# A context block's deferred norm steps moved from the third to the fourth key block of a hybrid diffusion backbone

**Profiler page.** The page is one execution under the profiler, slowest core; times in us unless marked ns, Lnnn a source line. Parts: engine busy times, 40 slices in busy tenths (PEclk is TensorE's granted clock), DMA queues, the critical chain, the costliest instruction groups (busy, mean ns, idle before and its releaser), DMA issues.

```text
span 2506.3 us, 39672 instructions; the slowest of 8 cores (2495.0 to 2506.3 us)
## 1 busy us (share of the span) xinstructions
PE 2358.2 (94%) x13368; PEld 1179.3 (47%) x13368; DVE 1110.6 (44%) x1653; ACT 1327.7 (53%) x1800; POOL 180.4 (7%) x258
## 2 busy tenths in 40 slices
PE   4979999999999999798799999999999999999997
PEld 1345555555555554544233333333345555555544
DVE  3513536642024412667265576676545531034213
ACT  1623457432135524557699999999966431133222
POOL 1000000000000000334200000000000000000000
PEclk9999999999999999899899999999999999999998
DMA  9563554773336641721322000001045553447522
GB/s 185 135 122 50 112 112 140 164 179 61 58 63 159 133 104 51 179 76 45 70 50 36 1 1 1 1 1 34 2 142 169 118 143 60 76 93 171 112 47 101
DMA packets 105361, 222.89 MB, mean 89 GB/s; under 512 B 15824, under 2 KB 38704, under 8 KB 104784
## 3 DMA queue, kind: packets, MB, share of 16 engines
q0 software_dynamic: 28640, 109.77, 25.7%
q1 hardware_dynamic: 76528, 110.58, 13.7%
HBM read 278.07 MB, written 43.06 MB: 128 GB/s over the span
## 4 chain that ended last, share of the span: by engine, by line
PE 82%; DVE 7%; ACT 4%; issue 4%; DMA 3%; SPq 0%; POOL 0%; DVEq 0%; ACTq 0%; POOLq 0%
PE psum L807 28%; PE psum L1153 10%; PE psum L1171 9%; PE psum L765 8%; PE psum L828 8%; PE psum L747 4%; PE psum L706 3%; PE psum L904 2%; DVE ntmp L2012 2%; PE psum L1095 2%; PE psum L884 2%; PE psum L915 1%; DMA xblk<-x 1%; PE psum L946 1%; DVE tpost L1578 1%
## 5 line engine op out<-in xcount | busy, mean ns | idle before, releaser
L807 PE MATMUL psum<-HB,wgu 128*128 128x512 bf16 (+2 forms) x4224 | 773.1, 343 | 0.0
L1549 ACT ACTIVATE pT<-psum 128x1024 bf16<-128x1024 f32 (+1 forms) x608 | 561.7, 999 | 48.7 <-PE psum L1153 44.7
L807 PEld LDWEIGHTS psum<-HB,wgu 128*128 128x128 bf16 x4224 | 407.7, 97 | 351.3
L1666 DVE SCALAR_TENSOR_TENSOR actb<-psum,fbias,tmpf 128x512 bf16<-128x512 f32 (+1 forms) x264 | 174.5, 661 | 595.4 <-PE psum L807 502.7
L1309 ACT ACTIVATE tmpf<-psum,fbias 128x512 f32<-128x512 f32 (+1 forms) x264 | 160.5, 614 | 335.9 <-PE psum L807 294.1
L2012 DVE RECIPROCAL ntmp<-psum 64x512 f32<-64x512 f32 x80 | 268.4, 3355 | 152.8 <-PE psum L1171 138.1
L765 PE MATMUL psum<-actb,wdb 128*128 128x512 bf16 (+1 forms) x1056 | 195.3, 344 | 0.0
L828 PE MATMUL psum<-actb,wdb 128*128 128x512 bf16 (+1 forms) x1056 | 190.7, 344 | 0.0
L1171 PE MATMUL psum<-pT,VG 128*128 128x512 bf16 (+1 forms) x608 | 178.4, 375 | 4.1 <-DVE QG L2023 4.1
L1153 PE MATMUL psum<-QG,KG 128*128 128x512 bf16 (+1 forms) x608 | 178.3, 375 | 4.2 <-ACT pT L1549 2.8
L1171 PE MATMUL psum<-pT,VM 128*128 128x512 bf16 (+1 forms) x608 | 177.5, 373 | 4.2 <-DVE HB L2023 3.9
(11 more groups left out here) (255 smaller groups left out, 2290.7 us busy)
## 6 DMA issues: line engine op xcount, KB each, us to landing
wgu<-wgu POOLq DMA_DIRECT2D x88, 512.0 KB, 6.5
x_scr<-xblk SPq DMA_DIRECT2D x12, 2048.0 KB, 8.4
xblk<-x_scr SPq DMA_DIRECT2D x12, 2048.0 KB, 12.0
wdb<-wdn POOLq DMA_DIRECT2D x32, 704.0 KB, 8.1
xblk<-x SPq DMA_DIRECT2D x9, 2048.0 KB, 11.6
awby<-ada_w POOLq DMA_DIRECT2D x16, 512.0 KB, 5.2
y<-xblk SPq DMA_DIRECT2D x4, 2048.0 KB, 9.7
awb<-ada_w POOLq DMA_DIRECT2D x13, 512.0 KB, 23.5
```

The source lines that it names most:

```text
L807: i = pe.matmul(ps[b][:, :m], wgu[s][:, kc, half * 128:(half + 1) * 128], HB[gi][:, kc, lt:lt + m], start=(kc == 0), stop=(kc == 7))
L1549: act.activation(pT[u % 4][:, :, :n], psum[:, b:b + 2, :n], AF.Exp, scale=0.125 if HEADS[j][0] == "g" else 96.0 ** -0.5).then_inc(*pe_x.in ...
L1666: dve.scalar_tensor_tensor(actb[:, hc, lt:lt + n], p[:, :n], fbias[:, hc, 1, v:v + 1], tmpf[t_i % 4][:, :n], ALU.add, ALU.mult).then_inc(* ...
```

**Timings so far.**

- median of 3 runs: 2504.87 us (2504.41 to 2668.02)
- the profiled execution's own time: 2507.85 us
- its span, slowest core (2): 2506.3 us
- spans of the 8 cores: 2495.0 to 2506.3 us
- PE busy: 2358.2 us (94%)
- ACT busy: 1327.7 us (53%)
- DVE busy: 1110.6 us (44%)
- POOL busy: 180.4 us (7%)
- key stage's last blocks on core 2: context 2048 starts on PE at 1052.37 us, latent 1024 at 1063.89 us, latent 1536 at 1076.00 us; the query stage starts at 1091.83 us

**Computes.**

```python
for l in range(DEPTH):
    hp = _modulate(_rmsnorm(xp, norm_pre[l, 0]), mp[:, 0], mp[:, 1])     # context
    hs = _modulate(_rmsnorm(xs, norm_pre[l, 0]), ms[:, 0], ms[:, 1])     # latent
    if l % 2 == 0:  op, os_ = _conv_mixers(hp, ...), _conv_mixers(hs, ...)
    else:
        qc, kc, vc, qm, ckv, kr = _attn_project(hp, *pargs, None)
        ...      # keys, values, latent keys; context and latent; then both attentions
    xp = xp + mp[:, 2][:, None, :] * _rmsnorm(op, norm_post[l, 0])
    xs = xs + ms[:, 2][:, None, :] * _rmsnorm(os_, norm_post[l, 0])
    fp = _modulate(_rmsnorm(xp, norm_pre[l, 1]), mp[:, 3], mp[:, 4])
    fs = _modulate(_rmsnorm(xs, norm_pre[l, 1]), ms[:, 3], ms[:, 4])
    xp = xp + mp[:, 5][:, None, :] * _rmsnorm(_swiglu(fp, ...), norm_post[l, 1])
    xs = xs + ms[:, 5][:, None, :] * _rmsnorm(_swiglu(fs, ...), norm_post[l, 1])

def _rmsnorm(x, g):
    return x * rsqrt(mean(x * x, axis=-1) + NORM_EPS) * g
def _modulate(h, shift, scale):
    return h * (1.0 + scale[:, None, :]) + shift[:, None, :]
```

**Patch.** In the plan of the last context block the second rstd (r1) goes from tick 27 to 29, the eight scalings (pre) from ticks 30 to 33 to ticks 44 to 47, and the eight shifts (mod) from ticks 31 to 34 to 46 to 49. The three drains go from key block 3 to key block 5. The plan is used in both layers; in layer 1 the norm after the last feed-forward has no pre, mod or second rstd.

```diff
-CLOSE_CTX = dict(start=0, mm0=(0, 0, 0, 2), r0=4, post=_even(8, n=8), sq1=(12, 14, 16, 18), mm1=(20, 22, 24, 26), r1=27,
-                 pre=_even(30, n=8, per=2), mod=_even(31, n=8, per=2))
+CLOSE_CTX = dict(start=0, mm0=(0, 0, 0, 2), r0=4, post=_even(8, n=8), sq1=(12, 14, 16, 18), mm1=(20, 22, 24, 26), r1=29,
+                 pre=_even(44, n=8, per=2), mod=_even(46, n=8, per=2))
...
         for bi, (gt, grp, lt, n, v) in enumerate(ATT_BLOCKS):      # TensorE, ScalarE and VectorE
-            if bi == 3:
+            if bi == 5:
                 side.drain()
```

**Estimate beforehand.** TensorE was taken to bound the kernel almost everywhere, except in key block 2. Wait 5.99 us plus slow matmuls 2.76 make 8.75, less 0.5 delay, about 8.3 us saved: 2496.6 us, 8 times in 10 between 2490 and 2503.5.

**After the run.** New time over old: 0.9975, so close to no change.

| | before | after |
|---|---|---|
| median of 15 runs | 2505.98 us (2504.41 to 2799.97) | 2502.82 us (2497.72 to 2880.03) |
| ratio, after to before | | 0.9975, 95% interval 0.9966 to 0.9985 |
| profiled execution, its own time | 2507.85 us | 2499.38 us |
| its span on the slowest core | 2506.3 us (core 2) | 2497.8 us (core 6) |
| mean of its eight spans | 2500.2 us | 2493.1 us |

In some executions one die runs at a lower clock and takes longer, whatever the kernel: seven of the 15 after did, so that their median is the longest of the other eight times (2497.7 to 2502.8 us, middle 2499.5), while the ratio leaves such runs out, as do the mean spans given with the experiments, which are taken over runs in which every core had a clock of 0.975 or more. The ratio says 0.9975 x 2506, which is 6.3 us less, with an interval of 3.8 to 8.5 us. That is well under 2%, but clear of the noise.

A forecast was written before the change was run, and what follows sets the result against it.

The forecast's parts named there:

- the clock's term: Key block 2, 16 matmuls behind TensorE's wait: without the pause they run in 3.62 us instead of 6.38, saving 2.76 us.
- the room on VectorE in the next block: Key block 3: VectorE idles 6.39 us before its first rotary product, so the eight scalings, 3.3 us, fit.
- Main cause: Key block 2: TensorE's 5.99 us wait for ScalarE's rstd step, queued behind block 2304's eight shifts, goes nearly whole.
- a delay of 0.5 us: Key block 3: shifts come between ScalarE's steps, ending about when key statistics are summed; 0.5 us allowed for delaying block 4.
- The second rstd's later tick: Last context block's norm: issuing the second rstd two ticks later costs nothing.
- The way to the other side: Key block 3: spread shifts bring back the 5.99 us wait, 2.76 us of slow matmuls and some 2 us; about 2507 us.

**Why the prediction was right, and where it was off.**

The forecast was 2496.6 us, 8.3 us less than before, and 2490 to 2503.5 us as its range; measured were 6.3 us less (3.8 to 8.5). The cause that it named held. Of its steps, the clock's term was a little too large, and one reading was wrong, the room on VectorE in the next block. The median of 2502.8 us is 6 us above the forecast and only 0.7 us inside the range; it is the longest of eight times between 2497.7 and 2502.8 us, so where it fell in the range is in part luck.

**Main cause.** The forecast was that TensorE's wait in key block 2 goes nearly whole, because it comes from a norm's shifts in ScalarE's queue. In key block 2, a context block of only 256 tokens, TensorE stood still for 5.99 us ahead of the statistics matmul. It waited for ScalarE's rstd step, which stood in ScalarE's queue behind eight shifts of another block's norm, which in turn waited for eight scalings on VectorE. TensorE needs that step not for its result: the step reads `ps[5]` in PSUM, which the statistics matmul writes next. The key's square, which the matmul does need, stood in the same queue and was ready only at 1060.56 us; so with another part of PSUM for that matmul about 3 us of the wait would have stayed, an estimate from these times that no run tests. The change puts both groups one block later, and the wait is gone on all eight cores. With the norm kept out of that block but 5.7 us of activations that nobody reads put on ScalarE ahead of the rstd step, the wait came back with 5.43 to 5.84 us, and the stretch from the start of key block 2 to the start of the query stage took 40.00 us, as before (39.74; 31.47 after the change). So it was the order of ScalarE's queue that cost the time, not the amount of work: ScalarE's busy time is 1327.7 us before and 1328.2 us after. The Trainium skill, "Perfetto Trace Analysis", Tensor Engine Instruction, says that the queues of ScalarE and VectorE are strictly first in, first out; the trace agrees, on core 2 before the rstd starts at 1062.93 us, 0.4 us behind the last shift, with one small copy between them, although its input had been there since 1056.8 us.

**The second term, the clock, was there but a little smaller.** The forecast gave the 16 slow matmuls behind the pause 2.76 us, from one core. They took 5.56 to 6.38 us on the six cores whose trace holds all 16, and 3.62 us after, so 1.9 to 2.8 us; the core read for the forecast was the one with the most. With the pause filled by 24 matmuls whose results nobody reads, and the norm left in its place, key block 3 fell from 11.69 to 9.34 us, 2.35 us. The granted clock shows it. Core 2 before, stretches in key blocks 2 and 3 (PE, PEld, DVE, ACT, POOL busy; granted clock; DMA share; GB/s):

```profile
1052.40:1057.60 5.20, 4.88 (x51) 4.12 (x49) 3.49 (x6) 2.48 (x6) 2.82 (x2) 0.99 0.97 224
1057.70:1063.60 5.90, 0.00 (x0) 0.00 (x0) 3.92 (x10) 4.62 (x12) 1.86 (x3) 0.92 0.49 174
1063.70:1066.00 2.30, 2.30 (x7) 0.80 (x8) 1.78 (x6) 1.10 (x3) 0.00 (x0) 0.50 0.28 94
1066.00:1070.00 4.00, 4.00 (x12) 1.53 (x11) 1.38 (x6) 0.60 (x1) 1.03 (x2) 0.56 0.87 262
1070.20:1076.00 5.80, 5.80 (x53) 3.54 (x51) 1.96 (x3) 2.51 (x4) 0.00 (x0) 1.00 0.42 153
```

The pause in the second line (no matmul at all) is followed by 0.50 and 0.56 of full clock, that is 1.2 GHz for most of 6 us, and then 1.00 again, 2.4 GHz. After the change the same matmuls have 1.00:

```profile
1050.00:1053.40 3.40, 3.40 (x17) 1.48 (x16) 3.16 (x9) 1.54 (x4) 1.60 (x3) 1.00 0.92 263
```

The Trainium skill, "TensorE: Matmul & The Clock Gate", Part 1, gives 426.7 ns from start to start of a 512-wide matmul at the low clock and 215.7 ns at the high one. The trace agrees: at the high clock 16 of them go by in 3.45 us, 216 ns each, and behind the pause nine take 4.00 us where two take 1.01, so seven in 2.99 us, 427 ns each.

**The steps cost little in the next, 512-wide block, but not for the reason given.** Forecast was a delay of 0.5 us there. Against the 9.34 us of that block when nothing of the norm is in it and the clock is full, it takes 9.68 us with the norm: 0.34 us; key block 4 takes 9.34 us in both. The forecast let the eight scalings (3.3 us) fit into the 6.39 us in which VectorE stood idle ahead of its first rotary product. That idleness held 2.8 us of the slow matmuls which the change removes: with the pause filled and the norm in its place VectorE is idle there for 3.62 us (core 1). After the change, on core 2, only 2.98 us lie between the end of VectorE's work on key block 2 (1054.24 us) and the end of the matmuls for the rotary keys (1057.22), and the scalings with their wait for ScalarE take 3.75. So they don't fit, and the product starts at 1058.06 us, about 0.7 us late. TensorE doesn't pause for it. The shifts end at 1058.64 us, 1.0 us after the key statistics are summed and not about with them, and the rstd step behind them holds the next statistics matmul back by about 0.2 us.

**The second rstd's later tick costs nothing.** That was the forecast. Moved alone, from tick 27 to 29, it left the wait at 6.00 us and the stretch at 39.48 us against 39.74.

**The sum.** Key block 2 to the query stage: forecast 8.25 us shorter, measured 8.27 us (39.74 to 31.47, medians of the cores). That close an agreement is in part luck: the clock's term came out 0.4 us smaller (2.35 us where the forecast had 2.76), the delay 0.16 us smaller, and key block 2 alone lost 6.1 us and not 5.99. What the rest of the program does with it: nothing, stages behind it take as long as before, so they begin and end earlier by that amount. The whole time gives 6.3 us with an interval up to 8.5, and the two agree within it. The difference of 2 us isn't resolved further: it is smaller than the spread of the eight cores' arrival at the key stage (1013.9 to 1019.4 us before, 1012.5 to 1019.0 after), and the time is that of the slowest.

**The way to the other side didn't occur.** That would have been the same wait of 6 us in key block 3, with the slow matmuls behind it, because the shifts stand at several points of that block. They stand at two, around the key's square, and TensorE doesn't wait there. With the steps issued at the end of key block 2 instead, all eight shifts came in one lump, TensorE waited 2.04 us for the squares of key block 3, and the stretch was 34.67 us instead of 31.47. Whether the lump or the earlier place does it, no run here shows.

**What to carry to other kernels.**

Side work that is woven into a busy stage is to be placed by what stands behind it in each engine's queue, and not by how much idle time the engine has: here 3.4 us of shifts, and their wait for another engine, held one small rstd step that TensorE needed at once, and cost 6 us. Put such steps behind the narrow block's own statistics, into a block whose matmuls are long enough, between its steps. When a wait of TensorE goes, look at the matmuls right behind it too: a pause costs its own length and then some matmuls at the low clock, here another 2 us or so. And idle time read from a stretch that holds such a pause is not the room that is left when the pause is gone: here 6.39 us became 3.0.

**What was not expected.**

A pause of only 2.04 us was already followed by the low clock, and only on some cores. With the scalings and shifts issued at the end of key block 2, the shifts came in one lump and TensorE paused 2.04 to 2.05 us in key block 3 on all eight cores; on four of them the matmuls behind it ran at full speed, on the other four not. Core 7 (the pause, then the matmuls) and core 5 (the same), in the columns of the stretches above:

```profile
1058.20:1060.20 2.00, 0.04 (x1) 0.00 (x0) 1.83 (x4) 2.00 (x6) 0.00 (x0) 1.00 0.63 215
1060.30:1063.80 3.50, 3.50 (x34) 3.26 (x35) 1.81 (x3) 1.64 (x3) 0.00 (x0) 0.60 0.87 271
```

```profile
1061.70:1063.70 2.00, 0.00 (x0) 0.00 (x0) 1.83 (x4) 2.00 (x6) 0.00 (x0) 1.00 0.29 96
1063.80:1066.00 2.20, 2.20 (x35) 1.96 (x35) 0.51 (x2) 1.59 (x3) 0.00 (x0) 1.00 0.94 290
```

The granted clock is 0.60 behind the pause on one and 1.00 on the other, with the same instructions and the same pause. On the four cores like core 7 (2, 3, 4 and 7) key blocks 3 and 4 took 1.4 to 1.7 us more together. The kernel before has such a place too: on its core 2, in key block 1, TensorE stands still for 1.96 us ahead of L1051, and the 32 value matmuls behind it take 3.62 us instead of 1.95.

What TensorE did before differs between the two groups of four. On cores 2, 3, 4 and 7 it had stood idle for 0.94 us in key block 2, ahead of its key matmuls; on the others for 0.27 to 0.60 us. Core 7, then core 5:

```profile
1047.67 1.03 PE L1034 MATMUL psum<-HB,wk_s 128*128 128x256 bf16 x8 [0.94 <-DVE tmpf L1914]
```

```profile
1051.12 1.03 PE L1034 MATMUL psum<-HB,wk_s 128*128 128x256 bf16 x8 [0.27 <-DVE tmpf L1914]
```

This goes with the loss on all eight cores. Whether it is its cause, no run here shows.
